# Attention: value products in pairs in every other unit, and transposed probabilities of six blocks copied out three and three

## What was changed

Value products of two key blocks are made one behind the other in units 0, 2 and 4, and none in units 1, 3 and 5. In pairs 4 to 7 the transposes of latent block 3 go to bank 5, ahead of the two context blocks; VectorE copies blocks 0 to 2 out of bank 4, and ScalarE blocks 3 to 5 out of bank 5. In pairs 0 to 3 the copies stay as they are.

```diff
--- before.py
+++ after.py
@@ -314,6 +314,10 @@
             lo, hi = window(pr, qt)
             n = (hi - lo + 1) * P
             return (0, n + CTX) if n + CTX <= CHUNK else (CHUNK - n, CHUNK + CTX)
+
+        def act_first(pr):
+
+            return NT if pr < 4 else NKB // 2
 
         def kv_head(pr):
             return pr // 2
@@ -671,10 +675,11 @@
                     pe.wait_ge(ptl_ready, u)
                     pe.wait_ge(ptc_ready, u)
                 off, end = score_span(pr, qt)
-                for n in range(hi - lo + 1):
-                    tr(PS[:, 4, n * P:(n + 1) * P], Pb[:, u % 4, off + n * P:off + (n + 1) * P], ident)
-                for n in range(2):
-                    last = tr(PS[:, 5, n * P:(n + 1) * P], Pb[:, u % 4, end - CTX + n * P:end - CTX + (n + 1) * P], ident)
+                blocks = [(off + n * P, kb) for n, kb in enumerate(range(lo, hi + 1))]
+                blocks += [(end - CTX + n * P, NT + n) for n in range(NC)]
+                for a, kb in blocks:
+                    bank, first = (5, act_first(pr)) if kb >= act_first(pr) else (4, lo)
+                    last = tr(PS[:, bank, (kb - first) * P:(kb - first + 1) * P], Pb[:, u % 4, a:a + P], ident)
                 last.then_inc(pt_done, 1)
 
             def values(pr, n):
@@ -718,8 +723,9 @@
                     scores(u + 2)
                 if pr < 4:
                     prob_transposes(u)
-                if pr and u % 8 <= 5:
+                if pr and u % 8 in (0, 2, 4):
                     values(pr - 1, u % 8)
+                    values(pr - 1, u % 8 + 1)
                 if pr >= 2 and u % 8 == 6:
                     o_again(pr - 2)
                 if pr and u % 8 == 7:
@@ -1053,8 +1059,9 @@
                 act.wait_ge(pt_done, u + 1)
                 if pr >= 2:
                     act.wait_ge(av_done, pr - 1)
-                fn(PT[pr % 2][:, hh, 4:6, qt * P:(qt + 1) * P], PS[:, 5, 0:CTX].rearrange("p (b t) -> p b t", b=2),
-                   ACT.Copy).then_inc(ptc_ready, 1)
+                nb = NKB - act_first(pr)
+                fn(PT[pr % 2][:, hh, NKB - nb:, qt * P:(qt + 1) * P],
+                   PS[:, 5, 0:nb * P].rearrange("p (b t) -> p b t", b=nb), ACT.Copy).then_inc(ptc_ready, 1)
 
             def o_copy(pr):
                 act.wait_ge(av_done, pr + 1)
@@ -1352,11 +1359,11 @@
 
                 pr, qt, hh = UNITS[u]
                 lo, hi = window(pr, qt)
-                nb = hi - lo + 1
+                nb = min(hi + 1, act_first(pr)) - lo
                 dve.wait_ge(pt_done, u + 1)
                 if pr >= 2:
                     dve.wait_ge(av_done, pr - 1)
-                cp(PT[pr % 2][:, hh, lo:hi + 1, qt * P:(qt + 1) * P],
+                cp(PT[pr % 2][:, hh, lo:lo + nb, qt * P:(qt + 1) * P],
                    PS[:, 4, 0:nb * P].rearrange("p (b t) -> p b t", b=nb)).then_inc(ptl_ready, 1)
 
             def o_natural(pr):
```

## The program it belongs to

```python
def windowed_sink_attention(q, k, v, k_ctx, v_ctx, sink):
    ...
    s_lat = jnp.where(allowed[None, :, None, None], s_lat, NEG_INF)
    ...
    p = jax.nn.softmax(jnp.concatenate([s_lat, s_ctx, s_sink], axis=-1), axis=-1).astype(v.dtype)
    ...
    o = (jnp.einsum('bnhgqk,bnkhd->bnqhgd', p_lat, vw)
         + jnp.einsum('bnhgqc,bchd->bnqhgd', p_ctx, v_ctx))
    return o.reshape(bsz, n, hq, dh)

def blocked_global_attention(q, k, v, k_ctx, v_ctx):
    ...
    k_all = jnp.concatenate([k, k_ctx], axis=1)
    v_all = jnp.concatenate([v, v_ctx], axis=1)
    ...
    def one_block(qblk):
        s = jnp.einsum('bqhgd,bkhd->bhgqk', qblk, k_all).astype(jnp.float32) * scale
        p = jax.nn.softmax(s, axis=-1).astype(v_all.dtype)
        return jnp.einsum('bhgqk,bkhd->bqhgd', p, v_all)

def reference(...):
    ...
        ox, oc = token_mixing(hx, hc, w_in[l], ...)
        x = x + g1 * rms_norm(ox, attn_post_norm[l])
        hx = rms_norm(x, ffn_pre_norm[l]) * (1 + sc2) + sh2
        fx = hierarchical_moe(hx, w_group[l], b_group[l], ...)
        x = x + g2 * rms_norm(fx, ffn_post_norm[l])
```

## The kernel as it stood

| | |
|---|---|
| time, median of 3 runs | 919.82 us (919.04 to 923.63) |
| profiled execution | 919.75 us, span 918.0 us |
| busy: TensorE, VectorE, ScalarE | 867.1, 413.3, 252.4 us |
| time in which attention's units run | about 180 to 321 us of the span |
| TensorE busy in 180 to 200, 220 to 240, 260 to 280, 280 to 300 us | 19.20, 19.01, 19.14, 19.56 us of 20 |
| ScalarE busy in the same stretches | 13.78, 12.61, 13.55, 11.30 us |
| granted TensorE clock in these stretches | 1.00 of full |

### One profiled run, no edit

How to read it: one execution, slowest core, us unless ns; L and a number is a source line. 1 busy time by engine, 2 the same in 40 slices (tenths; PEclk the granted TensorE clock), 3 DMA queues, 4 the chain that set the end, 5 groups by cost and what they waited for, 6 DMA issues and landing times.

```text
span 918.0 us, 11583 instructions
## 1 busy us (share of the span) xinstructions
PE 867.1 (94%) x4131; PEld 440.7 (48%) x4131; DVE 413.3 (45%) x762; ACT 252.4 (28%) x508; POOL 41.5 (5%) x70
## 2 busy tenths in 40 slices
PE   3999999899999999859999999999999999999996
PEld 1445645665666545444344434443444345434533
DVE  1116443777777513463344433443343334333435
ACT  3134222566566433221121112111211121112102
POOL 2101011000000000030000000000000000000002
PEclk9999999999999999969999999999999999999998
DMA  9985414400000270159999999999999999999993
GB/s 322 384 338 196 171 34 151 183 1 1 1 1 1 93 275 1 56 218 329 379 397 389 395 397 394 390 397 397 390 394 397 395 389 397 397 391 393 397 395 123
DMA packets 104584, 246.67 MB, mean 269 GB/s; under 512 B 5844, under 2 KB 6044, under 8 KB 104552
## 3 DMA queue, kind: packets, MB, share of 16 engines
q1 hardware_dynamic: 103712, 244.36, 70.9%
q0 software_dynamic: 528, 1.28, 0.6%
q10 hardware_dynamic: 312, 0.60, 0.2%
HBM read 244.13 MB, written 2.10 MB: 268 GB/s over the span
## 4 chain that ended last, share of the span: by engine, by line
PE 91%; DVE 4%; ACT 3%; issue 2%; DMA 1%; SPq 0%; POOL 0%; DVEq 0%; ACTq 0%
PE PS L847 24%; PE PS L905 12%; PE PS L598 6%; PE PS L739 6%; PE PS L513 5%; PE PS L691 4%; PE PS L835 4%; PE PS L816 3%; PE PS L817 3%; PE PS L836 3%; PE PS L675 3%; PE PS L463 3%; PE PS L826 2%; PE PS L656 2%; PE PS L677 1%
## 5 line engine op out<-in xcount | busy, mean ns | idle before, releaser
L847 PE MATMUL PS<-slot,xT 128*64 128x512 f32 x1024 | 226.2, 594 | 1.1 <-DVE xT L1543 1.1
L847 PEld LDWEIGHTS PS<-slot,xT 128*64 128x64 f32 x1024 | 71.8, 137 | 143.5 <-issue 143.5
L1559 DVE TENSOR_TENSOR acc<-PS,acc 128x512 f32<-128x512 f32 x128 | 80.5, 680 | 99.7 <-PE PS L836 99.7
L905 PE MATMUL PS<-slot,hidT 128*64 128x512 f32 x512 | 116.7, 598 | 0.8 <-DVE hidT L1582 0.8
L905 PEld LDWEIGHTS PS<-slot,hidT 128*64 128x64 f32 x512 | 34.1, 136 | 64.3 <-issue 63.3
L1150 ACT ACTIVATE xg<-PS 128x512 f32<-128x512 f32 x16 | 9.6, 598 | 197.0 <-PE PS L817 197.0
L1382 DVE TENSOR_REDUCE mx<-PS 128x1 f32<-128x768 f32 (+2 forms) x64 | 54.8, 856 | 15.5 <-PE PS L663 9.3
L598 PE MATMUL PS<-win,hT 128*128 128x512 f32 (+1 forms) x160 | 57.7, 511 | 0.0
L835 PE MATMUL PS<-yH,MT 128*128 128x512 f32 x136 | 57.6, 423 | 0.0
L739 PE MATMUL PS<-wout,oT 128*128 128x512 f32 x128 | 56.5, 594 | 0.8 <-ACT oT L1067 0.8
L816 PE MATMUL PS<-xhigh,M 128*128 128x512 f32 x128 | 52.7, 412 | 1.5 <-DVE M L1526 1.5
(11 more groups left out here) (223 smaller groups left out, 1019.7 us busy)
## 6 DMA issues: line engine op xcount, KB each, us to landing
slot<-in_w_gate SPq DMA_DIRECT2D x128, 512.0 KB, 11.3
slot<-in_w_up SPq DMA_DIRECT2D x128, 512.0 KB, 11.4
slot<-in_w_down SPq DMA_DIRECT2D x64, 1024.0 KB, 13.0
mslot<-in_w_mod SPq DMA_DIRECT2D x12, 2048.0 KB, 10.3
win<-in_w_in SPq DMA_DIRECT2D x8, 768.0 KB, 16.5
wout<-in_w_out SPq DMA_DIRECT2D x1, 4096.0 KB, 12.7
xin<-in_x SPq DMA_DIRECT2D x2, 1024.0 KB, 6.8
x<-in_x SPq DMA_DIRECT2D x1, 2048.0 KB, 7.7
```

The source lines that it names most:

```text
L847: last = mm(PS[CAP * e:CAP * (e + 1), 3 + m, :], xT[:, k, CAP * e:CAP * (e + 1)], slot[j][:, e, k % 4, :], start=(k == 0), stop=(k == KD - 1))
L905: last = mm(PS[CAP * e:CAP * (e + 1), 6 + n, :], hidT[:, f, CAP * e:CAP * (e + 1)], down_slot(4 + f // 2)[:, e, f % 2, n * 512:(n + 1) * 512],
L1559: tt(a, PS[:, (5, 6, 7, 0, 1, 5, 6, 7)[s], :], a, ALU.add).then_inc(acc_added, 1)
```

## On the chip

The kernel now needs 1.1% more time.

The changed kernel takes 929.98 us (median of 4 runs, 929.72 to 931.65) against 920.38 us (median of 4 runs of the kernel before, 919.04 to 923.63): 1.0111 times the time before, 95% interval 1.0096 to 1.0126. That is 9.6 us slower, where 6.2 us were forecast and the range ended at 929.0 us.

What follows compares the result with a forecast made beforehand. The prediction took ScalarE's loop to bound odd units in pairs 4 to 7 and TensorE to bound the first half: about 8.9 us lost, 2.7 us gained, so 6.2 us slower, 926.0 us, range 922.0 to 929.0.

Steps and rivals of the forecast that it cites:

- odd units of the second half are held by ScalarE: Pairs 4 to 7: ScalarE's copy-then-exponential loop sets odd units at 2.33 us; two units take 5.70 against 5.01 us.
- 8.9 us were forecast: Pairs 4 to 7: 8.3 us lost by even and odd units, 0.8 us by units 6 and 7, pair 4 slightly less.
- slightly less: Pair 4: its narrower value products make it lose slightly less than the other pairs of the second half.
- The longer copy: Pairs 4 to 7: ScalarE's copy grows by a block, estimated from 0.10 us per 128 columns; units 6 and 7 lose 0.1 us each.
- the first half: Pairs 0 to 3: ScalarE makes the exponential before the copy, so TensorE stays the limit; 2.7 us gained.
- The saving of a join: First half: joining two product groups saves 0.15 us behind and as much ahead, 0.3 us in nine places, 2.7 us.
- The expert stage only shifted: Expert stage, after attention: it should only shift, with no gain or loss counted.

## Afterwards

### Why the loss was larger than forecast

A unit is one head's attention for one tile of queries, eight of them in a pair of heads. In each pair units 0, 2 and 4 now have the value products of two key blocks, units 1, 3 and 5 none. Attention got 10.2 us longer: 8.3 us in pairs 4 to 7, 1.9 us in pairs 1 to 3.

**The main cause, forecast rightly: odd units of the second half are held by ScalarE.** The prediction said that an odd unit without value products would take about 2.33 us, as ScalarE copies the transposed blocks and only then makes the next exponential, and an even one 3.37 us. The changed kernel shows 2.34 and 3.36 us, together 5.70 us against 5.01 us for two such units in the kernel before. With half of the exponential left out, which made it 0.33 us shorter, an odd unit fell by 0.32 us to 2.02 us and the even one stayed. With ScalarE's copy back at two blocks, 0.10 us shorter, and the products joined in this half, the odd unit took 2.23 us, 0.11 us less. That shows the loop. Work taken from an odd unit of TensorE freed time that TensorE couldn't use, and the same work in an even unit was paid in full. It is the order on ScalarE that ties the loop: the exponential's factor was ready at 270.72 us, and the exponential began at 271.84 us, behind the copy. What the other order would give, no run here shows.

Pairs 4 to 7 lost 8.3 us, where 8.9 us were forecast. Most of that difference lies in pair 4, whose value products are narrower: its three joins cost 1.6 us, where 2.1 us were counted and only "slightly less" expected.

**The longer copy: right.** The prediction put ScalarE's copy of three blocks instead of two at 0.10 us more. It took 0.49 against 0.39 us. Alone, with the products left one block a unit, it cost 0.9 us in the whole kernel, in the units that had no value products or narrow ones. On top of the joined products it cost 2.0 us in pairs 4 to 7 (83.72 against 81.67 us), as the odd units then go by ScalarE's loop too; the joining itself cost 6.3 us there.

**Where it failed: the first half.** The prediction took TensorE for the limit of pairs 0 to 3 after the change too, as ScalarE's order there lets an odd unit use what an even one left over, and counted 2.7 us gained. The first half lost 1.9 us. That is a miss of 4.6 us, more than the whole distance between forecast and result. It looked at the engine whose order differs between the halves and left out VectorE, whose order is maximum, factor, copy. This chain can't begin before the unit's scores are there, and the next transposes wait for the copy at its end. In the changed kernel it ran from 209.37 to 210.77 us, 1.40 us, and the next transposes began at 210.88 us, while ScalarE's copy had been done since 210.20 us; the odd units took 1.71, 1.84 and 1.71 us. With the maximum cut to its first 128 columns, the odd units fell to 1.20, 1.41 and 1.41 us with even units the same within 0.03 us, which shows VectorE as what held them. In the kernel before, TensorE's value products covered that chain: all units of pair 2 were busy on TensorE for 16.34 of 16.34 us, and the same short maximum left its units with value products as they were (2.41, 1.98, 2.30, 2.08, 1.87 and 2.30 us). With joined products in the first half alone, pairs 1 to 3 lost the same 1.9 us, and pairs 4 to 7 took what they took before, so the loss doesn't come from the other half.

**The saving of a join: real, and rarely collected.** The prediction counted 0.3 us for each of nine joins in the first half. In units 0 and 1, with the short maximum in both kernels, it was 0.34 us (4.39 us with the products apart, 4.05 us joined). Over all nine joins the joined kernel was then 0.20, 0.34 and 0.31 us faster in the three pairs, 0.85 us instead of 2.7, as VectorE's copy behind the transposes held the other odd units. In the changed kernel as it stands no pair of units in the first half got faster by the join: 2.42 + 1.99 = 4.41 us became 2.85 + 1.71 = 4.56 us.

What the 0.34 us consist of isn't shown. Value products use half of the array's columns for each head (128*64 in the rows), transposes and scores all of them. The Trainium skill says, in "TensorEngine Tiling (Array Packing)", section "Key Properties", that changing the tiling mode drains TensorE. The rows don't single out such a drain: in the first half the weight load ahead of each group of value products stood idle for 0.17 us, but the one ahead of two mask products, which use all columns, for 0.16 us too, and ahead of the groups in the second half, but for one that waited for a copy, no idle time is shown.

**The expert stage only shifted**, as the prediction said: from the last unit's transposes to the end it takes 603.5 us before (918.0 − 314.46) and 603.3 us after (928.0 − 324.66).

### What to carry to other kernels

Work of the busiest engine that is spread over all steps also covers the other engines' chains in each step. Before two portions are joined, take the step that is left without one and follow every loop through it, on each engine that the next step waits for, not only the one that looks tight. Here loops of 2.34 us on ScalarE and 1.71 us on VectorE stood against what TensorE had left: by estimate 1.5 us (2.51 us less 1.01 us of products) and 1.2 us (the first odd unit with the short maximum). If such a loop can't run ahead, the step without a portion gets no shorter than the loop, while the step with two is paid in full. The 0.8 and 0.5 us that this leaves unused in an odd unit are more than the 0.34 us that a join can save.

### What the runs showed that was not expected

- A wait named "issue" can be a data wait. The transposes at 210.88 us are listed with 0.33 us of "issue", and start 0.11 us after VectorE's copy ends, as those at 215.70 us, which are put down to the copy, start 0.10 us after theirs.
- With the maximum shortened, a second chain stood right behind the first: transposes, copy and next transposes through the same bank, 1.41 us for three blocks. Taking one limit away gave 0.3 to 0.5 us in these units.
- The kernel with joined products in the first half alone took 4.5 us more than the kernel before, though its pairs 1 to 3 lost only 1.9 us. Most of the rest goes with stretches at the lower of TensorE's two clock levels: it was granted 0.57 in 30 to 34 us and 0.66 in 176 to 181 us of its span, where the kernel before was granted 1.00. The kernel with the copies of three and three blocks alone had the first of these stretches too (0.90 in 26 to 30 us, 0.68 in 30 to 34 us). What it costs can be read from two marks on VectorE in unchanged code, its first copy to modcol near 25 us and its first product into rope_tmp near 68 us: they stand 43.97 and 43.98 us apart in these two, and 42.28 us apart in the kernel before, 1.7 us less. Whether such a stretch comes also differs between executions of one kernel: the kernel before took 918.99 to 920.05 us where the granted clock was 0.988 over the span, 920.15 to 920.35 us at 0.986, and 920.85 to 921.78 us at 0.984. What sets it off stays open: in 26 to 30 us TensorE was busy for 2.29 us in the kernel whose clock then fell, and for 2.38 us in the kernel before, whose clock stayed up.
